# Moving the split activations of the 512-token stages from 0 to 64 modulo 128 bytes in SBUF

**Profile.** One profiled execution on the slowest core, in us unless ns is written; L12 is line 12 of the kernel. 1 busy time (PEld: TensorE's weight loads), 2 busy tenths in 40 slices (PEclk: granted clock), 3 DMA queues, 4 the chain that ended last, 5 costly groups with the idle time before them and its releaser, 6 DMA issues.

```text
span 2494.6 us, 37076 instructions
## 1 busy us (share of the span) xinstructions
PE 2471.3 (99%) x13524; PEld 2080.7 (83%) x13524; DVE 1416.2 (57%) x1904; ACT 1045.8 (42%) x1563; POOL 984.9 (39%) x729
## 2 busy tenths in 40 slices
PE   9999999999999999999999999999999999999999
PEld 8999999957777789988777788888887678888887
DVE  6888114366446678841596756553355855666213
ACT  5556324275334455542565332232244843222222
POOL 3001554402224430045353655555454045555443
PEclk9999999999999999999999999999999999999999
DMA  4233333202112233333321222232332122232322
GB/s 160 97 108 96 110 100 108 78 3 60 60 60 87 100 102 101 102 115 97 110 93 51 93 95 99 92 101 93 100 126 83 57 92 101 93 101 93 110 93 85
DMA packets 72188, 230.97 MB, mean 93 GB/s; under 512 B 9297, under 2 KB 9553, under 8 KB 72082
## 3 DMA queue, kind: packets, MB, share of 16 engines
q1 hardware_dynamic: 64128, 216.27, 26.5%
q10 hardware_dynamic: 7954, 13.26, 1.7%
HBM read 220.58 MB, written 5.24 MB: 91 GB/s over the span
## 4 chain that ended last, share of the span: by engine, by line
PE 94%; DVE 4%; ACT 1%; issue 1%; DMA 0%; POOL 0%; ACTq 0%; SPq 0%; DVEq 0%
PE PS L306 24%; PE PS L308 23%; PE PS L307 23%; PE PS L820 5%; PE PS L822 5%; PE PS L821 5%; PE PS L2222 1%; DVE ast__155 L3494 0%; PE PS L1864 0%; PE PS L2248 0%; PE PS L1845 0%; PE PS L2883 0%; PE PS L2234 0%; PE PS L2894 0%; PE PS L3467 0%
## 5 line engine op out<-in xcount | busy, mean ns | idle before, releaser
L300 POOL TENSOR_TENSOR wlo<-wraw,whi 128x512 fp32r<-128x512 f32 (+2 forms) x354 | 465.0, 1313 | 1448.2 <-ACT whi L292 1448.0
L306 PE MATMUL PS<-xh,whi 128*128 128x512 f32 (+1 forms) x1672 | 621.1, 371 | 5.3 <-POOL wlo L301 3.0
L308 PE MATMUL PS<-xh,wlo 128*128 128x512 f32 (+1 forms) x1672 | 614.1, 367 | 0.0
L307 PE MATMUL PS<-xl,whi 128*128 128x512 f32 (+1 forms) x1672 | 613.9, 367 | 0.0
L292 ACT ACTIVATE whi<-wraw 128x1024 fp32r<-128x1024 f32 (+2 forms) x354 | 354.4, 1002 | 591.8 <-PE PS L308 577.4
L301 POOL TENSOR_TENSOR wlo<-wraw,whi 128x512 fp32r<-128x512 f32 (+2 forms) x354 | 529.5, 1496 | 0.0
L306 PEld LDWEIGHTS PS<-xh,whi 128*128 128x128 f32 x1672 | 313.4, 187 | 62.0 <-POOL wlo L301 3.8
L308 PEld LDWEIGHTS PS<-xh,wlo 128*128 128x128 f32 x1672 | 313.5, 187 | 52.8
L307 PEld LDWEIGHTS PS<-xl,whi 128*128 128x128 f32 x1672 | 313.5, 187 | 52.1 <-issue 1.4
L306 PE MATMUL PS<-hid2h,whi 128*128 128x512 f32 x560 | 218.4, 390 | 0.0
L308 PE MATMUL PS<-hid2h,wlo 128*128 128x512 f32 x560 | 217.9, 389 | 0.0
(11 more groups left out here) (550 smaller groups left out, 5037.7 us busy)
## 6 DMA issues: line engine op xcount, KB each, us to landing
wraw<-w_up_dram SPq DMA_DIRECT2D x96, 512.0 KB, 3.2
wraw<-w_dn_dram SPq DMA_DIRECT2D x48, 512.0 KB, 3.3
wraw<-w_f1gu_dram SPq DMA_DIRECT2D x44, 512.0 KB, 3.2
wraw<-w_f2gu_dram SPq DMA_DIRECT2D x44, 512.0 KB, 3.2
wraw<-w_hyin_dram SPq DMA_DIRECT2D x24, 512.0 KB, 3.3
wraw<-w_win_dram SPq DMA_DIRECT2D x18, 512.0 KB, 3.2
wraw<-w_gate_dram SPq DMA_DIRECT2D x16, 512.0 KB, 3.3
wraw<-w_pg_dram SPq DMA_DIRECT2D x16, 512.0 KB, 3.3
```

Of the source, the lines that this page charges most:

```text
L300: pool.tensor_tensor(wlo[:, s, 0:half], wraw[:, s, 0:half], whi[:, s, 0:half].bitcast(F32), ALU.subtract)
L306: pe.matmul(out_, whi[:, s, a:b], xhi, start=start, stop=False, skip_group_check=True)
L307: pe.matmul(out_, whi[:, s, a:b], xlo, start=False, stop=False, skip_group_check=True)
L308: return pe.matmul(out_, wlo[:, s, a:b], xhi, start=False, stop=stop, skip_group_check=True)
```

**Starting point.**

| what | value |
|---|---|
| time, median of 3 runs | 2495.74 us (2495.37 to 2495.75) |
| span of the profiled execution | 2494.6 us |
| PE (TensorE matmul) busy | 2471.3 us, 99% |
| PEld (weight load, overlaps PE) busy | 2080.7 us, 83% |
| DVE, ACT, POOL busy | 1416.2, 1045.8, 984.9 us |
| granted TensorE clock | 9 (tenths, 90% or more) in all 40 slices |
| chain that ended last | PE 94%, of it 70% in the three matmuls of one helper (lines 306 to 308) |

**Reference program.**

```python
def swiglu(h, w_gate, w_up, w_down):
    return (jax.nn.silu(h @ w_gate) * (h @ w_up)) @ w_down
...
    h = h + m                                   # mixer, on 528 tokens
    f = swiglu(rmsnorm(h, ffn2_pre_g[l]), ffn2_w_gate[l], ffn2_w_up[l], ffn2_w_down[l])
...
def conv_ffn(h, w_up, conv_w, conv_b, w_down):
    g, u = jnp.split(h @ w_up, 2, axis=-1)
    g = causal_dwconv(g, conv_w, conv_b)
    return (jax.nn.gelu(g, approximate=True) * u) @ w_down
```

**Change tried.** The split activation of the 512-token stages begins 64 bytes earlier, at offset 960 instead of 1024 of its region, and the combined tiles of the second gate/up stage begin 64 bytes later. What lay next to them (a scratch row of that stage and two tiles of the side product that follows it) moves by 64 bytes so that nothing overlaps. No instruction is added, removed or reordered.

```diff
-        xh512 = at("xh512", o_x + 1024, [P, DT, T], F32R)
-        xl512 = at("xl512", o_x + 1024 + 4 * DT * T, [P, DT, T], F32R)
+        xh512 = at("xh512", o_x + 960, [P, DT, T], F32R)
+        xl512 = at("xl512", o_x + 960 + 4 * DT * T, [P, DT, T], F32R)
         f512 = at("f512", o_x + 1024 + 4 * DT * T, [P, DT, T])
...
-            tops = at(name + "tops", o_big + 24 * n, [P, 4, 2, 4, w2], F32R)
-            topr = at(name + "topr", o_big + 24 * n, [P, 4, 2, 4, w2])
+            o_tops = o_big + 24 * n + (0 if H == 2 else 64)
+            tops = at(name + "tops", o_tops, [P, 4, 2, 4, w2], F32R)
+            topr = at(name + "topr", o_tops, [P, 4, 2, 4, w2])
...
-        led = s_gate_up("f2gu", "n3", "ffn2_pre", T, summed, B + 45056, B + 94208, PLAIN["f2gu"])
-        ple = PlePart(2, (o_x + 9216, o_x + 13312, B + 45056, B + 94208), (3, 5, 1, 6))
+        led = s_gate_up("f2gu", "n3", "ffn2_pre", T, summed, B + 45120, B + 94208, PLAIN["f2gu"])
+        ple = PlePart(2, (o_x + 9152, o_x + 13248, B + 45056, B + 94208), (3, 5, 1, 6))
```

**Estimate beforehand.** The prediction took TensorE to bound the kernel, busy through the whole span. Saving 2 ns on 5280 products gives 10.6 us less: 2495.7 - 10.6 = about 2485 us, range 2464 to 2520.

**After the run.** Run time went up by 0.84%.

The changed kernel takes 2517.64 us (2513.84 to 2517.97) against 2495.74 us: 1.0084 times as long, 95% interval 1.0073 to 1.0096. The profiled execution agrees: its span went from 2494.6 to 2515.9 us, 21.3 us more, and TensorE's busy time from 2471.3 to 2494.3 us.

What follows compares the result with a forecast made beforehand.

Steps and rivals of the forecast that it cites:

- TensorE sets the time and each nanosecond on a product counts: Whole span: TensorE always busy, products back to back; 1 ns on all 5280 moved products is 5.3 us.
- Starts off a multiple of 128 cost nothing and give 2 ns back, on every product: Moved rows, judged from the gate/up stages: 2 ns saved on each of 5280 products, 10.6 us less.
- Likeliest case, faster, 2485 us: Whole kernel: 2495.7 us falls by 10.6 us to about 2485 us; chance of faster 0.43.
- the counter-case: 512-column products on moved rows: 6 ns more each, 3936 x 6 ns = 23.6 us, giving 2519 us; chance of slower 0.33.
- Starts counted modulo 128: Moving rows go from a multiple of 128 to 64 modulo 128; TensorE's reading speed at such starts decides.

**Why the prediction was wrong: a saving seen on short rows was carried over to long ones.**

**The cause.** A matmul here reads a stationary tile whose rows start at multiples of 512 bytes from the weight slots' begin, and a moving row. Where the two starts differ by a multiple of 256 bytes, 512-column products begin 227.0 ns apart and 256-column ones 120.0. Where they differ by 64 bytes, to either side, it is 233.0 and 117.7. The change moved the activations of 3 x 1312 long and 3 x 448 short products from the first state to the second: 3936 x 6.0 - 1344 x 2.3 = 20.5 us, of the 21.9 us measured (2495.74 to 2517.64). That it is the pair of addresses is shown: with the whole arena moved by 64 bytes the kernel took 2495.64 us; with the activations moved by 256 bytes instead of 64, 2495.72 us; and with the weights moved by 64 bytes along with them the moved products returned to 389 ns, while the products on activations that had stayed went from 389 to 395 ns and the kernel took 2513.04 us.

**TensorE sets the time and each nanosecond on a product counts: right.** Busy time rose by 23.0 us and the span by 21.3, with the same instructions and the same clock.

**Starts off a multiple of 128 cost nothing and give 2 ns back, on every product: wrong for long rows, right for short ones.** The 2 ns came from the first gate/up stage, whose products of 264 columns at mixed starts begin 121.5 ns apart, and from 256-column products at 120.0. Modulo 256 those mixed starts are multiples of 32, and only one row in eight agrees with the weights, so this group was itself mostly out of step. On the 256-column products the gain was indeed 2.3 ns. But three quarters of the moved products, 3936 of 5280, have 512 columns, and there the same shift cost 6.0 ns. The prediction had taken the overhead as one constant per product. The four distances between starts, with a straight line drawn through the two lengths of each state, say otherwise: in step (a distance of a multiple of 256 bytes) a product costs 107.0 / 256 = 0.418 ns a column and 13.0 ns besides; out of step (233.0 - 117.7) / 256 = 0.450 ns a column and 2.4 ns besides. Read so, the shift trades a fixed cost for a rate; no run shows why. The two lines cross near 10.6 / 0.032 = 330 columns, an estimate from these four numbers with no product of such a length timed here; the 264-column products fit it, with 264 x 0.450 + 2.4 = 121.2 against 121.5 ns measured. Cutting the long products of the conv-up stages of the changed kernel into halves confirms the short end: 117.7 ns each, and 2521.47 us for the kernel. But in that kernel's trace 256-column products of the second gate/up stage, at unchanged addresses, began 113.6 ns apart where the changed kernel has 117.3. With 113.6 the lines would cross near 390 columns, so the line out of step and the crossing hold for these stretches at most.

**Likeliest case, faster, 2485 us: wrong; the counter-case was nearly what happened.** The prediction's case for the other side was that long rows would pay the 6 ns that already stood in the profile, on the only 512-column products whose rows start at 16 modulo 128 (395 against 389 ns), for 2519 us. Those rows start at 144 modulo 256, so they were out of step with the weights all along. That group had the columns of most of the work, the 264-column group did not; it should have had the greater weight. The counter-case came within 1.4 us of the measured time, in part by luck: it put the cost down to the start of the row alone and left out the gain on the short products.

A second group in the profile before spoke the same way and was not weighed, a stage with 512-column products on rows that start at 0, 64 and 128 modulo 256 in turn, two in three of them out of step. These are the first and the last of 17 successive matmuls:

```profile
574.67 0.40 PE L307 MATMUL PS<-cl,whi 128*128 128x512 f32 x1
...
578.40 0.40 PE L308 MATMUL PS<-ch,wlo 128*128 128x512 f32 x1
```

They begin 3.73 / 16 = 233.1 ns apart, where products on rows in step began 227.0 ns apart.

**Starts counted modulo 128: wrong as the measure.** With the activations moved by 128 bytes the kernel still took 2515.64 us. Neither 64 nor 128 is special; 256 is where it repeats.

The Trainium skill, on the page SBUF — State Buffer (section A bandwidth-pool intuition that's wrong (but worth ruling out)), gives the weight load a second read port of its own, independent of the one for the moving operand. Taken to mean that where one operand lies cannot matter to the other, it is not what these runs show: the distance between the two moved a 512-column product by 6 ns. The page TensorE: Matmul & The Clock Gate of the Trainium skill (section Back-to-back issue gap) says that the spacing of products in a stream is set by the weight load and the matmul together; with that the trace agrees so far as the same 512 columns take 227.0 or 233.0 ns by how the stationary and the moving rows lie to each other.

What stays open is what in the reading of the two rows makes the difference, as no run here looks inside it; why short products out of step have more than one distance at the same addresses; and what other distances than 0, 64, 128 and 192 modulo 256 cost, as no run sets one.

**What to carry to other kernels.**

Where fp32r products follow one another without a gap, each with its own weight load as here, look at the start of the moving row against the start of the stationary row modulo 256 bytes: with 512 columns let them agree, with 256 columns let them differ. Before carrying a saving per instruction from one group of rows to another, check that the two have the same size; a cost with a fixed part and a part per column can change sign in between. And to find out which operand an address effect belongs to, move the whole arena first, then one operand, then its partner.

**What I had not expected of the hardware.**

The relation of two operands' addresses counts, not the address of either: 389 ns for a 512-column product with both at 64 modulo 128, 395 with one. It shows with the roles exchanged too, with the activation as stationary operand and the unmoved weights moving: there a shift by 128 bytes took all three groups of products up, from 399, 389 and 390 to 404, 395 and 395 ns, while a shift by 64 bytes took up two (to 402 and 393 ns) and left the third at 389. And being out of step has a good side: 256-column products began 117.7 ns apart against 120.0, and in one stretch 113.6.
